# Where the gelus and gate products of a state-space layer stand: half of them among the last attention ticks, or all behind them

## What was changed

All four gelus, casts and subtractions stand behind the last tick, and so do all sixteen gate products. Their order is now tile k outside and output tile m inside.

```diff
-        Y_FIRST = 2
+        Y_FIRST = 0
 # ScalarE, in the loop over ticks n
                 if n == 3:
                     pair_keep()
-                if n == 5:
-                    y_gate(0)
-                    y_gate(1)
-                if n == 7:
-                    for q in range(Y_FIRST):
-                        y_upper(q)
             for q in range(Y_FIRST, AT):
                 y_gate(q)
                 y_upper(q)
 # VectorE
-                if n == 8:
-                    dve.wait_ge(*ssm_made(AT - 1, 2))
-                    for q in range(Y_FIRST):
-                        y_lower(q)
...
+            dve.wait_ge(*ssm_made(AT - 1, 2))
             for q in range(Y_FIRST, AT):
                 y_lower(q)
 # TensorE
-                for m in GLU_FIRST.get(n, ()):
-                    glu(m, 0, Y_FIRST)
...
-            glu(3, 0, Y_FIRST)
             pair_product(A_PAIRS - 1)
-            for m in range(AT):
-                glu(m, Y_FIRST, AT)
+            for k in range(AT):
+                for m in range(AT):
+                    glu(m, k, k + 1)
```

## The program it belongs to

```python
oa = chunk_band_attention(qa, ka, va, even_rel_bias[e])
y = (einsum(x_r, c_re) - einsum(x_i, c_im) + d_skip * ug)      # state-space output, 512 x 512
y = jax.nn.gelu(y).reshape(b_, s_, MIX_B_WIDTH)
ob = y * jax.nn.sigmoid(y @ glu_w + glu_b)
mix = jnp.concatenate([oa, ob], axis=-1) @ even_w_out[e]
```

## Where the time went without the edit

| what | number |
|---|---|
| kernel, median of 3 | 1211.2 us |
| profiled execution: its time, its span | 1211.29 us, 1209.5 us |
| TensorE busy over the span, granted clock | 1188.7 us (98%), 0.997 |
| VectorE, ScalarE, GpSimd busy | 34%, 35%, 43% |
| 136 to 145 us: TensorE busy, granted clock | 8.22 of 9.00 us, 0.95 |
| 145 to 172 us: TensorE busy, granted clock | 27.0 of 27.0 us, 1.00 |
| 172 to 180 us: TensorE busy, granted clock | 7.37 of 8.00 us, 1.00 |
| gelu of one tile; cast to the upper part; subtraction | 0.63; 0.63; 0.69 us (medians) |
| ScalarE table loads around the first two gelus | at 144.36 and 147.31, 1.28 us each |
| last transposes of attention on TensorE | at 173.07, 0.63 us |

### Profiler output for the unedited kernel

The page is one execution under the profiler, slowest core; times in us unless marked ns, Lnnn a source line. Parts: engine busy times, 40 slices in busy tenths (PEclk is TensorE's granted clock), DMA queues, the critical chain, the costliest instruction groups (busy, mean ns, idle before and its releaser), DMA issues.

```text
span 1209.5 us, 14969 instructions
## 1 busy us (share of the span) xinstructions
PE 1188.7 (98%) x6221; PEld 970.2 (80%) x6221; DVE 409.7 (34%) x661; ACT 423.2 (35%) x577; POOL 522.2 (43%) x270
## 2 busy tenths in 40 slices
PE   7999999999999999999999999999999999999996
PEld 6877768988888888888887777778988888888885
DVE  8369462811101110000804777758211111110007
ACT  6345674332323222122225555533323222221220
POOL 6897514344444444444343222214444444444440
PEclk9999999999999999999999999999999999999998
DMA  8622315253333333233253121111633333233311
GB/s 210 184 78 68 97 66 196 67 142 98 105 88 104 87 105 104 88 105 89 62 163 87 53 70 53 53 33 56 174 93 99 91 101 104 88 105 92 101 52 70
DMA packets 152642, 117.30 MB, mean 97 GB/s; under 512 B 18688, under 2 KB 138536, under 8 KB 152576
## 3 DMA queue, kind: packets, MB, share of 16 engines
q1 hardware_dynamic: 152576, 116.36, 32.8%
HBM read 112.00 MB, written 3.17 MB: 95 GB/s over the span
## 4 chain that ended last, share of the span: by engine, by line
PE 93%; DVE 4%; ACT 1%; DMA 1%; issue 0%; SPq 0%; POOL 0%; DVEq 0%; ACTq 0%
PE ps L1480 18%; PE ps L1482 17%; PE ps L1481 17%; PE ps L1502 9%; PE ps L1504 9%; PE ps L1503 9%; PE ps L1901 2%; PE ps L1927 2%; PE ps L1912 1%; PE ps L1510 1%; PE ps L1718 1%; PE ps L1729 1%; PE ps L1945 1%; DVE stats L1353 1%; PE ps L1659 1%; PE ps L1947 1%
## 5 line engine op out<-in xcount | busy, mean ns | idle before, releaser
L571 POOL TENSOR_TENSOR wlo<-raw,whi 128x1024 fp32r<-128x1024 f32 x189 | 454.3, 2408 | 630.8 <-ACT whi L674 629.9
L1480 PE MATMUL ps<-xhi,whi 128*128 128x512 f32 (+1 forms) x1000 | 379.6, 380 | 0.0
L1482 PE MATMUL ps<-xhi,wlo 128*128 128x512 f32 (+1 forms) x1000 | 374.4, 374 | 0.0
L1481 PE MATMUL ps<-xlo,whi 128*128 128x512 f32 (+1 forms) x1000 | 374.3, 374 | 0.0
L674 ACT CAST whi<-raw 128x1024 fp32r<-128x1024 f32 x189 | 199.9, 1063 | 207.9 <-PE ps L1504 180.8
L1480 PEld LDWEIGHTS ps<-xhi,whi 128*128 128x128 f32 x1000 | 188.5, 188 | 41.0 <-issue 6.4
L1482 PEld LDWEIGHTS ps<-xhi,wlo 128*128 128x128 f32 x1000 | 188.4, 188 | 33.8
L1481 PEld LDWEIGHTS ps<-xlo,whi 128*128 128x128 f32 x1000 | 188.6, 189 | 32.3
L1022 DVE TENSOR_TENSOR gt<-ps,sg 128x512 f32<-128x512 f32 x44 | 30.4, 692 | 372.6 <-PE ps L1482 372.6
L1502 PE MATMUL ps<-whi,ghi 128*128 128x512 f32 x352 | 137.1, 390 | 0.0
L1504 PE MATMUL ps<-whi,glo 128*128 128x512 f32 x352 | 137.0, 389 | 0.0
(11 more groups left out here) (219 smaller groups left out, 1071.3 us busy)
## 6 DMA issues: line engine op xcount, KB each, us to landing
raw<-in_ffn_w SPq DMA_DIRECT2D x132, 512.0 KB, 3.8
raw<-in_odd_w_in SPq DMA_DIRECT2D x24, 512.0 KB, 3.8
raw<-in_even_w_in SPq DMA_DIRECT2D x16, 512.0 KB, 4.6
h<-in_x SPq DMA_DIRECT2D x8, 512.0 KB, 5.0
raw<-in_even_w_out SPq DMA_DIRECT2D x8, 512.0 KB, 3.6
raw<-in_odd_w_out SPq DMA_DIRECT2D x8, 512.0 KB, 3.5
bias<-rel_scratch SPq DMA_DIRECT2D x8, 256.0 KB, 4.2
out<-h SPq DMA_DIRECT2D x3, 512.0 KB, 2.6
```

Of the source, the lines that this page charges most:

```text
L571: eng.tensor_tensor(lo, raw_of(b), hi, ALU.subtract).then_inc(w_lo, 1)
L1480: eng.matmul(o_, w_hi_, x_hi_, start=start, stop=False)
L1481: eng.matmul(o_, w_hi_, x_lo_, start=False, stop=False)
L1482: return eng.matmul(o_, w_lo_, x_hi_, start=False, stop=stop)
```

## Timing with the edit

The kernel now needs 0.55% more time.

The changed kernel takes 1218.01 us (median of 4 runs, 1217.4 to 1218.2) against 1211.24 us (4 runs, 1210.94 to 1211.3): ratio 1.0055, 95% interval 1.0043 to 1.0068, so 6.8 us slower. Its profiled execution took 1217.4 us, 6.1 us more than that of the kernel before.

The account below looks back on a forecast made before the run. The prediction took TensorE to bound this stretch; 4.7 us for the later end of the gate products plus 0.2 us for the clock, on the kernel before, gave 1216.1 us, 8 in 10 between 1214.4 and 1218.4.

Parts of the forecast that it names:

- The early products are filler, and the ticks will not get shorter without them.: Last ticks: without the 24 matmuls TensorE waits for the softmax chain; last transposes, at 173.07, move 0.1 us at most.
- Freed ScalarE and VectorE bring nothing.: Middle of the loop: two gelus and two table loads (1.28 us each) leave, freeing ScalarE where nobody waits for it.
- The other side named in the forecast: Freed ScalarE and VectorE pull the softmax chain forward, recovering TensorE gaps of 0.78, 0.37, 0.26 us: 1209.8 us; faster 1%.
- Products: 48 matmuls instead of 24, +4.7 us.: Behind the last tick: all 48 matmuls, 0.23 us each, end near 188.6 instead of 183.9 us.
- the sigmoid, which it took to be in time: End of the gate products: the sigmoid of the first bank ends before the products do, near 188.6 us.
- Start of the products at 177.7 us, as before: Behind the last tick: first gelu, cast and subtraction serve tile 0 instead of tile 2, so products start at about 177.7.
- 0.2 us for the clock: TensorE's clock: about 5 us of new gaps arise and may add some tenths; 0.2 us allowed.
- the bound "up to 2.5": Upper limit, 2.5 us, of the allowance for TensorE's clock after the new gaps.

## Afterwards

### Why the prediction was right, and where its sum was off

The forecast was 1216.1 us, between 1214.4 and 1218.4; the kernel took 1218.0, 1.9 above the forecast and 0.4 below the upper bound.

The main cause of the 6.8 us: 24 matmuls that had run inside TensorE's waits for the softmax chain were moved behind it, where nothing runs beside them and TensorE is the bound. With filler matmuls in the emptied places, so that the ticks were as busy as before, the kernel still took 1216.45 us, 5.3 us more than the kernel before. The rest, 1.56 us, came back with the filler: it is the price of the emptied ticks themselves. In the traces this part is 0.95 us, and nearly all of it stands before the first gate product, where TensorE ran at half its clock.

Times below are counted from the start of the scores of attention piece 9 on TensorE (the third last of twelve), 159.94 us in the kernel before and 159.57 in the changed one, because the runs differ a little up to there.

*The early products are filler, and the ticks will not get shorter without them.* Right. The prediction read this from ScalarE's exponentials, each released by VectorE: a chain that never waited for TensorE's gate products. In the changed kernel TensorE waits 4.73 us in four gaps of the last ticks, and the last transposes start 13.03 us after the scores of piece 9, before it was 13.13; the prediction had allowed them 0.1 us. A dense TensorE timeline was thus no proof that its work set the pace there: the engine was busy and the chain beside it equally long.

*Freed ScalarE and VectorE bring nothing.* Right. With the products alone moved, and the two early gelus with their two table loads left among the ticks, the kernel took 1217.98 us, as much as with everything moved (1218.01 us). The Trainium skill, in "ScalarE: Activation LUTs" under "Rules for kernel authors", says to do all calls of one table set before switching to another; by that rule the change would have gained. The loads do cost ScalarE 1.28 us each here, but in a stretch where TensorE did not wait for it.

*The other side named in the forecast, the softmax chain pulled forward, 1209.8 us.* It did not occur; ScalarE's earlier exponentials of piece 7 (at 145.64 us instead of 148.60) only lengthened VectorE's wait before the scores of piece 9, 3.69 us instead of 1.11, because TensorE delivered these as late as before.

*Products: 48 matmuls instead of 24, +4.7 us.* Right in kind and about half a microsecond short. From the first gate product to the output projection it took 11.38 us, before 6.14 us, so +5.24 us. At the prediction's own price, 4.90 us for 21 matmuls, 48 take 11.2 us and end at 188.9 from a start at 177.7, 5.0 us later than before; the 188.6 it wrote down is 0.3 us too early. The other 0.2 us are the sigmoid, which it took to be in time. ScalarE loads the sigmoid's table only once the first bank is complete, at 187.71 us; the sigmoid follows at 189.00, and TensorE waited 0.17 us for it. With the order alone changed, the same 0.17 us appear and the kernel took 1211.01 us against 1211.18, so the order as such costs nothing.

*Start of the products at 177.7 us, as before, and 0.2 us for the clock.* This is the step that was mis-sized. The products started 18.88 us after the scores of piece 9, before 17.81: 1.07 us lost where 0.2 was forecast. The four gaps were foreseen, at about 5 us, but priced too low. The granted clock was 0.50 from 172 to 178 us, and the last value product took 4.15 us instead of 2.38, so it ended near 178.5 us, after the first gelu tile's lower part was ready (177.06 + 0.69 = 177.75 us) and not before. With filler in the gaps the clock stayed at 1.00, the product took 2.37 us, and the start was 17.97 us after the scores. The Trainium skill says in "TensorE: Matmul & The Clock Gate", under "Part 1: The HAM clock gate (the "warmup" mystery)", that the throttled state is the default, that activity releases it, and that the gate knows two ratios, half and full. The trace agrees: 0.50 after the gaps, and 1.00 again from 178 us, when TensorE had worked without a gap since 174.37.

The 0.2 us for the clock had been taken from a number that is not the clock. The row of the kernel before for 136 to 145 us reads (TensorE, its weight loads, VectorE, ScalarE, GpSimd busy, then the clock):

```profile
136.00:145.00 9.00, 8.22 (x101) 6.89 (x101) 5.03 (x19) 4.11 (x7) 0.95 (x2) 1.00 0.12 46
```

0.95 us is GpSimd's busy time; the granted clock was 1.00, with a gap of 0.78 us in that stretch. So the 0.95 in the table before and in the prediction is misread, no row of the kernel before showed a fallen clock there, and that the bound "up to 2.5" covered what the clock then cost was luck.

The sum of the two, 5.24 + 1.07 = 6.31 us, is what the traces show for the stretch, where 4.7 + 0.2 had been forecast. With 0.37 us less before it and 0.17 us more behind it this makes the 6.11 us between the two profiled executions. The medians differ by 6.8 us; the profiled execution of the changed kernel was the shortest of its four, and where the longer ones lose their time was not traced.

### What to carry to other kernels

Work of the bounding engine that stood between the steps of a long chain on other engines was free there, and behind the chain, where that engine alone set the pace, it cost its full length: before moving such work, ask whether the place it leaves gets shorter, which is read from what releases each link of the chain, not from how busy the engine is. One may try it with filler: matmuls whose result nobody uses, put into the suspected holes, show whether there was room, and what the holes cost through the clock. Before grouping the functions of one table on ScalarE, ask whether another engine waits for ScalarE there; here none did, and two table loads less were worth nothing.

### What the runs showed of the hardware

The clock fell to half although no single gap of TensorE was longer than 1.76 us. In the changed kernel it fell inside the third of the four gaps, which lasted from 170.84 to 172.60 us; gaps of 0.80 and 1.49 us, with work of about 4 and 1.1 us behind them, came before. The rows of the two microseconds around the fall (same columns as above):

```profile
170.00:171.00 1.00, 0.84 (x8) 0.60 (x6) 0.38 (x4) 0.58 (x3) 0.00 (x0) 1.00 0.91 373
171.00:172.00 1.00, 0.00 (x0) 0.00 (x0) 0.43 (x2) 1.00 (x4) 0.00 (x0) 0.58 0.00 0
```

With one tile's products left among the ticks, and gaps of 0.57 and 1.07 us, the clock stayed at 1.00. Whether the length of a gap or the sum of several decides is not shown. A matmul that does no useful work can therefore shorten a kernel: 24 of them, added to the changed kernel, made it 1.56 us faster.
